# A two-layer hybrid encoder in fp32 on one core: the spare TensorE products taken out of the beginning and the router

## The chip, the cores and the metric

The kernel runs on one core of one Trainium2 chip. Its time is the device time of one execution in microseconds (us); the number of a kernel is the median of its runs. The profiled execution has a time of its own and, inside it, a span from the first to the last instruction.

## The reference

The input is 256 tokens of 1024 channels, fp32. Each of two layers mixes tokens and then channels, with an RMS norm before and after each part and a residual around it:

```python
for l in range(DEPTH):
    h = rms_norm(x, pre_mix_g[l])
    y = token_mixer(h, ...)            # w_in, Fourier branch, gated branch, w_out
    x = x + rms_norm(y, post_mix_g[l])
    h = rms_norm(x, pre_ffn_g[l])
    if l % 2 == 0:
        y = swiglu(h, ffn_w1[l // 2], ffn_w3[l // 2], ffn_w2[l // 2])
    else:
        y = moe_swiglu(h, router_w, router_b, moe_w1, moe_w3, moe_w2)
    x = x + rms_norm(y, post_ffn_g[l])
```

The mixture of experts takes, for each token, router logits over 8 experts, the two largest of them, a softmax over these two, and adds the two experts' SwiGLU outputs with these weights.

## The kernel before

**Products.** Every large weight is split into a high and a low fp32r half, and every large product is three TensorE products (high by high, low by high, high by low; lines 1284 to 1286). Weights arrive in 413 units of 1 MB each (128x2048 fp32) in a ring of six buffers `raw`; SyncE issues the loads. For each unit ScalarE writes the high half `w_hi` (line 406) and VectorE the low half `w_lo` (line 772).

**Order.** Each engine runs a program written out by hand, in order, and the engines meet by semaphores; there is no scheduler. So an instruction of TensorE holds up all that stands behind it on TensorE, whether anyone reads its result or not.

**The beginning.** SyncE loads `x` in two halves, the identity matrix, unit 0 in four quarters and then whole units. GpSimd loads one row of gains. TensorE's program is: nine products of a block of zeros in `zbuf`, which VectorE writes first (line 1759; the result, in `bank[2]`, is not read); two products that spread the row of gains over 128 partitions (line 1763; they raise `gain_ps`); two products of the identity with itself through `keep_warm` (line 1341; not read); then 16 transposes of `xn` (line 1292), four for each quarter. VectorE multiplies `x` by the gains (line 1227), quarter by quarter, as soon as `gain_ps` is raised, and each quarter releases its four transposes. ScalarE and VectorE then split the transposed quarters and the weights of unit 0, and the large products begin.

**The router.** `route()` stands between the second token mixer and the gather. The x of token tile 0 is already transposed there. `logits(0)` and `logits(2)` are small products (line 1730) for tile 0; three `keep_warm` products follow; `route_T(1)` and `route_T(3)` transpose tile 1 when VectorE has finished its x (line 833), VectorE copies the transposes (line 1259), and `logits(1)`, `logits(3)` follow. `zero_sums()` clears four banks (line 1582), three more `keep_warm` products follow, and TensorE then waits for the mask of the two chosen experts. VectorE computes it from the logits (lines 1137 to 1154). Five small products count the tokens of each expert (line 1753). VectorE turns the counts into places and writes the selection matrix `S_all` in two tiles (lines 1181 and 1182, shown as `gT_hi`, whose space it uses). Meanwhile TensorE runs seven `keep_warm` products. `gather()` waits for a tile of `S_all` and then collects the tokens in the order of the experts by 32 products (line 1560), 16 of them in its first half. The experts' products follow.

Of the kernel before, what the change touches and what calls it, by code (L numbers as in the profile page):

```python
# [7 lines left out]
P = 128  # L8
# [55 lines left out]
def build(nc, x, units_a, units_b, consts, gains, gain_ch, ln_gb, w_spatial, b_spatial, router_w, router_b, out):  # L64
    with ExitStack() as ctx:
        def sb(name, shape, dt):
            return ctx.enter_context(nc.sbuf_tensor(name, shape, dt))

        def sem(name):
            return ctx.enter_context(nc.semaphore(name))  # L70
# [13 lines left out]
        zbuf = sb("zbuf", [P, 3, NT, FW], F32)  # L84
# [8 lines left out]
        spare = sb("spare", [P, 16], F32)  # L93
# [22 lines left out]
        start = sb("start", [P, NE], F32)  # L116
# [35 lines left out]
        ident = cst[:, C_ID:C_ID + P]  # L152
# [8 lines left out]
        bank = [ctx.enter_context(nc.psum_tensor(f"bank{i}", [P, CW], F32)) for i in range(8)]  # L161
# [11 lines left out]
        first_lo = sem("first_lo")  # L173
        ident_loaded = sem("ident_loaded")
        ones_ok = sem("ones_ok")
        blank_ok = sem("blank_ok")
        gain_ps = sem("gain_ps")
        unit_landed = [sem(f"unit_landed{i}") for i in range(RAW)]
        hi_ready = sem("hi_ready")
# [578 lines left out]
        def _(dve):  # L758
# [460 lines left out]
                nc.vector.tensor_tensor(w_lo[:, 0, cols], raw[:, 0, cols], w_hi[:, 0, cols].bitcast(F32), ALU.subtract)\  # L1219
                    .then_inc(first_lo if i < 3 else lo_ready, 1)  # L1220

            nc.vector.memset(zbuf[:, 1, 0, 0:P], 0.0).then_inc(blank_ok, 1)
            nc.vector.memset(eps[:, :], RMS_EPS).then_inc(eps_ok, 1)
            dve.wait_ge(gain_ps, 1)
            for q in range(4):
# [55 lines left out]
        def _(pe):  # L1281
# [6 lines left out]
            def transposed(tensor, base, q):  # L1288

                for k in range(4):  # L1290
                    c0 = (q // 2) * CW + k * P
                    last = nc.tensor.transpose(bank[base + q][:, k * P:(k + 1) * P], tensor[:, q % 2, c0:c0 + P], ident)  # L1292
                last.then_inc(hT_ps, 1)
# [38 lines left out]
            def route_T(q):  # L1332

                pe.wait_ge(x_ready, 4 * 2 + POS[q] + 1)
                transposed(x_res, 4, q)

            def keep_warm(spare, count):

                for _ in range(count):  # L1340
                    nc.tensor.matmul(spare[:, 0:P], ident, ident, start=True, stop=True)  # L1341

            def weights(slot, k):
                cols = slice(k * CW, (k + 1) * CW)
# [211 lines left out]
            def gather():  # L1556

                def part(k, t, x):
                    last = nc.tensor.matmul(bank[k % 4][:, :], x[:, t, k * P:(k + 1) * P], S_all[:, t, :],  # L1560
                                            start=t == 0 and x is xg_hi, stop=t == NT - 1 and x is xg_lo)
                    if t == NT - 1 and x is xg_lo:
                        last.then_inc(packed_ps, 1)

                for t in range(NT):
                    pe.wait_ge(S_all_ok, t + 1)
                    pe.wait_ge(xg_h, t + 1)
                    for k in range(4):
                        part(k, t, xg_hi)
                    pe.wait_ge(xg_l, t + 1)  # L1570
                    for k in range(4):
                        part(k, t, xg_lo)
                for k in range(4, KD):
                    pe.wait_ge(packed_d if k % 2 else packed_a, (k - 4) // 2 + 1)
                    for t in range(NT):
                        part(k, t, xg_hi)
                        part(k, t, xg_lo)

            def zero_sums():

                for q in range(4):
                    nc.tensor.matmul(bank[4 + q][:, :], ident_r[0:1, :], ident_r[0:1, 1:2].broadcast_to([1, CW]),
                                     start=True, stop=True)
# [140 lines left out]
            def route():  # L1724

                def logits(q):
                    t, h = q % 2, q // 2
                    pe.wait_ge(xT_rest if t else xT_ok, h + 1)
                    for k in range(4 * h, 4 * h + 4):
                        last = nc.tensor.matmul(bank[0][:, t * NE:(t + 1) * NE], xT[:, k, t * P:(t + 1) * P], rwg[:, k, :],  # L1730
                                                start=k == 0, stop=k == KD - 1)
                    return last

                pe.wait_ge(rwg_ok, 1)
                pe.wait_ge(post_ok, 4 * 2 + 2)
                logits(0)
                logits(2)
                keep_warm(bank[2], 3)
                route_T(1)
                route_T(3)  # L1740
                logits(1)
                logits(3).then_inc(logit_ps, 1)
                pe.wait_ge(id_ok, 1)
                zero_sums()
                keep_warm(bank[2], 3)

                pe.wait_ge(cst_loaded, 16)
                pe.wait_ge(mask_ok, 1)
                pe.wait_ge(tri_ok, 1)
                tri, ones = S[:, 0, :], S[:, 1, :]  # L1750
                for col, parts in ((0, ((tri, 0),)), (1, ((ones, 0), (tri, 1))), (2, ((ones, 0), (ones, 1)))):
                    for i, (m, t) in enumerate(parts):
                        last = nc.tensor.matmul(bank[3][:, col * NE:(col + 1) * NE], m, mask[:, t, :],
                                                start=i == 0, stop=i == len(parts) - 1)
                last.then_inc(count_ps, 1)

            pe.wait_ge(blank_ok, 1)
            for _ in range(9):
                nc.tensor.matmul(bank[2][:, 0:P], zbuf[:, 1, 0, 0:P], zbuf[:, 1, 0, 0:P], start=True, stop=True)  # L1759
            pe.wait_ge(pre_loaded, 16)  # L1760
            pe.wait_ge(ones_ok, 1)
            for h in range(2):
                last = nc.tensor.matmul(bank[h][:, :], zbuf[0:1, 0, 0, 0:P], gain_pre[0:1, h * CW:(h + 1) * CW],
                                        start=True, stop=True)
            last.then_inc(gain_ps, 1)
            pe.wait_ge(ident_loaded, 16)
            keep_warm(bank[2], 2)
            for q in range(4):
                pe.wait_ge(xn_ready, q + 1)
                transposed(xn, Z[0], q)  # L1770
            mixer(0)
            dense()
            mixer(1)
            route()
            keep_warm(bank[2], 7)
            gather()
            moe_round(0)
            last_expert(0)
# [106 lines left out]
```

## Time and profile before

| | us |
|---|---|
| median of 3 runs | 1465.55 |
| lowest, highest | 1464.52, 1466.77 |
| profiled execution | 1466.36 |
| its span | 1464.4 |
| TensorE busy in the span | 1450.4 |

The profile gives, for one execution, the busy time of each engine, a chain of work followed back from the last instruction, and a timeline. In the timeline an fp32 product appears as two TensorE records, a transpose and an fp32r product as one.
### The profile page before, as it was taken

Reading aid. Unit: us, or ns where it says so; the run is one execution under the profiler, and the core shown is the slowest. Engines: PE = TensorE matmul, PEld = TensorE weight load, DVE = VectorE, ACT = ScalarE, POOL = GpSimd, SP = SyncE. Lnnn points to the kernel's source line nnn. Section 1 sums busy time; section 2 is a strip of 40 time slices with the busy share of each in tenths; the row PEclk is TensorE's granted clock in tenths of the full one; section 3 lists DMA queues with packets and bytes.
Section 4 is the critical chain, followed back from the end, with each engine's and each line's share of the span. In section 5 each row is a group of like instructions: output and inputs, shape, how many; then the busy total and the mean of one; then the engine's idle time right before and its main releaser. Section 6 shows DMA issues by size and latency. Waiting matters only on the chain.

```text
span 1464.4 us, 18374 instructions
## 1 busy us (share of the span) xinstructions
PE 1450.4 (99%) x6601; PEld 1199.1 (82%) x6601; DVE 1155.4 (79%) x892; ACT 963.7 (66%) x773; POOL 9.0 (1%) x21
## 2 busy tenths in 40 slices
PE   9999999999999999999999999999999999999997
PEld 7888888887888888888888888888888888888885
DVE  5648754557657888888988888898898888889886
ACT  5444544346445677777777777777777777778765
POOL 1000000000000000000000000000000000000000
PEclk9999999999999999999999999999999999999999
DMA  9644555555444499999999999999999999999993
GB/s 371 223 173 172 205 198 176 196 180 196 175 174 158 169 362 375 367 361 371 371 361 365 381 355 374 363 373 354 367 369 364 363 379 364 359 376 361 359 370 128
DMA packets 62796, 441.50 MB, mean 301 GB/s; under 512 B 7120, under 2 KB 7376, under 8 KB 10016
## 3 DMA queue, kind: packets, MB, share of 16 engines
q1 hardware_dynamic: 61200, 435.87, 79.2%
q0 software_dynamic: 1552, 5.03, 1.0%
q8 instruction: 29, 0.48, 0.1%
q14 instruction: 15, 0.12, 0.0%
HBM read 439.83 MB, written 1.05 MB: 301 GB/s over the span
## 4 chain that ended last, share of the span: by engine, by line
PE 97%; DVE 1%; ACT 1%; issue 0%; DVEq 0%; ACTq 0%
PE bank L1284 30%; PE bank L1286 30%; PE bank L1285 30%; PE bank L1596 2%; PE bank L1292 1%; PE bank L1560 1%; PE bank L1635 0%; PE bank L1637 0%; PE bank L1394 0%; PE bank L1405 0%; DVE w_lo L772 0%; PE bank L1341 0%; PE bank L1496 0%; DVE x_res L833 0%; PE bank L1759 0%; ACT w_hi L406 0%
## 5 line engine op out<-in xcount | busy, mean ns | idle before, releaser
L772 DVE TENSOR_TENSOR w_lo<-raw,w_hi 128x2048 fp32r<-128x2048 f32 x401 | 912.8, 2289 | 213.8 <-ACT w_hi L406 212.5
L406 ACT ACTIVATE w_hi<-raw 128x2048 fp32r<-128x2048 f32 x401 | 766.2, 1916 | 190.7 <-PE bank L1286 190.7
L1284 PE MATMUL bank<-w_hi,hT_hi 128*128 128x512 f32 x1320 | 522.1, 396 | 0.7 <-DVE hT_lo L822 0.4
L1286 PE MATMUL bank<-w_hi,hT_lo 128*128 128x512 f32 x1320 | 514.8, 390 | 0.0
L1285 PE MATMUL bank<-w_lo,hT_hi 128*128 128x512 f32 x1320 | 514.1, 389 | 0.0
L1286 PEld LDWEIGHTS bank<-w_hi,hT_lo 128*128 128x128 f32 x1320 | 247.7, 188 | 52.7
L1284 PEld LDWEIGHTS bank<-w_hi,hT_hi 128*128 128x128 f32 x1320 | 248.1, 188 | 51.2 <-DVE w_lo L772 1.7
L1285 PEld LDWEIGHTS bank<-w_lo,hT_hi 128*128 128x128 f32 x1320 | 248.3, 188 | 49.4
L1284 PE MATMUL bank<-w_hi,gT_hi 128*128 128x512 f32 x524 | 205.3, 392 | 0.0
L1286 PE MATMUL bank<-w_hi,gT_lo 128*128 128x512 f32 x524 | 204.2, 390 | 0.0
L1285 PE MATMUL bank<-w_lo,gT_hi 128*128 128x512 f32 x524 | 203.9, 389 | 0.0
L1286 PEld LDWEIGHTS bank<-w_hi,gT_lo 128*128 128x128 f32 x524 | 98.4, 188 | 20.7
L1285 PEld LDWEIGHTS bank<-w_lo,gT_hi 128*128 128x128 f32 x524 | 98.4, 188 | 19.9
L1284 PEld LDWEIGHTS bank<-w_hi,gT_hi 128*128 128x128 f32 x524 | 98.4, 188 | 19.8
L566 ACT ACTIVATE gT_hi<-bank 128x512 fp32r<-128x512 f32 x56 | 33.6, 599 | 69.6 <-PE bank L1596 69.6
L561 ACT ACTIVATE zbuf<-bank,grs 128x512 f32<-128x512 f32 x56 | 38.7, 691 | 44.2 <-PE bank L1286 44.2
L1039 DVE TENSOR_TENSOR gT_lo<-bank,gT_hi 128x512 fp32r<-128x512 f32 x56 | 38.3, 684 | 1.4 <-ACT gT_hi L566 1.4
L1035 DVE TENSOR_TENSOR zbuf<-bank,zbuf 128x512 f32<-128x512 f32 x56 | 38.3, 684 | 1.1 <-PE bank L1286 1.1
L1596 PEld LDWEIGHTS bank<-cst,zbuf 128*128 128x128 f32 x224 | 27.8, 139 | 7.2
L1596 PE MATMUL bank<-cst,zbuf 128*128 128x128 f32 x224 | 33.5, 271 | 0.0
L531 ACT ACTIVATE zbuf<-bank,rstd 128x256 f32<-128x256 f32 x22 | 9.3, 471 | 32.1 <-PE bank L1286 32.1
L772 DVE TENSOR_TENSOR tok_lo<-raw,tok_hi 128x2048 fp32r<-128x2048 f32 x11 | 25.2, 2288 | 6.5 <-ACT tok_hi L406 6.5
(187 smaller groups left out, 710.5 us busy)
## 6 DMA issues: line engine op xcount, KB each, us to landing
raw<-units_b SPq DMA_DIRECT2D x336, 1024.0 KB, 7.1
raw<-units_a SPq DMA_DIRECT2D x76, 1024.0 KB, 4.8
gain_post<-gains POOLq DMA_DIRECT2D x4, 512.0 KB, 3.9
x_res<-x SPq DMA_DIRECT2D x2, 512.0 KB, 4.8
raw<-units_a SPq DMA_DIRECT2D x4, 256.0 KB, 6.4
gain_pre<-ln_gb POOLq DMA_DIRECT2D x2, 512.0 KB, 7.5
gain_pre<-gains POOLq DMA_DIRECT2D x2, 512.0 KB, 4.4
out<-x_res SPq DMA_DIRECT2D x4, 256.0 KB, 2.3
```

Of the source, the lines that this page charges most:

```text
L406: nc.scalar.activation(home(like)[0], raw[:, like % RAW, :], ACT.Copy).then_inc(hi_ready, 1)
L561: nc.scalar.activation(silu_x, bank[0][:, :], ACT.Silu, scale=grs[:, 1:2]).then_inc(siluX_ok, 1)
L566: nc.scalar.activation(dst, bank[1][:, :].rearrange("p (f s) -> p f s", f=4), ACT.Copy).then_inc(gTx_h, 1)
L772: nc.vector.tensor_tensor(low, raw[:, like % RAW, :], high.bitcast(F32), ALU.subtract).then_inc(lo_ready, 1)
L1035: nc.vector.tensor_tensor(hid_x, bank[1][:, :], silu_x, ALU.mult).then_inc(hidX_ok, 1)
L1039: nc.vector.tensor_tensor(low, bank[1][:, :].rearrange("p (f s) -> p f s", f=4), hi.bitcast(F32), ALU.subtract).then_inc(gTx_l, 1)
L1284: nc.tensor.matmul(dst, xh, wh, start=start, stop=False)
L1285: nc.tensor.matmul(dst, xh, wl, start=False, stop=False)
L1286: return nc.tensor.matmul(dst, xl, wh, start=False, stop=stop)
L1292: last = nc.tensor.transpose(bank[base + q][:, k * P:(k + 1) * P], tensor[:, q % 2, c0:c0 + P], ident)
L1560: last = nc.tensor.matmul(bank[k % 4][:, :], x[:, t, k * P:(k + 1) * P], S_all[:, t, :], start=t == 0 and x is xg_hi, stop=t == NT - 1 and ...
L1596: last = nc.tensor.transpose(bank[1][:, f * P:(f + 1) * P], hid_x[:, f * P:(f + 1) * P], ident)
```

## The change

It leaves out all TensorE products whose result nobody reads: 9 and 2 in the beginning, 3, 3 and 7 around the router, 24 in all. The block of zeros that VectorE wrote for the first nine, and the semaphore `blank_ok`, go with them. What remains stands in the same order on every engine, and every other wait remains.

```diff
@@ VectorE, first instruction of its program
-            nc.vector.memset(zbuf[:, 1, 0, 0:P], 0.0).then_inc(blank_ok, 1)
             nc.vector.memset(eps[:, :], RMS_EPS).then_inc(eps_ok, 1)
@@ TensorE, the helper
-            def keep_warm(spare, count):
-                for _ in range(count):
-                    nc.tensor.matmul(spare[:, 0:P], ident, ident, start=True, stop=True)
@@ TensorE, route()
                 logits(0)
                 logits(2)
-                keep_warm(bank[2], 3)
                 route_T(1)
                 route_T(3)
                 logits(1)
                 logits(3).then_inc(logit_ps, 1)
                 pe.wait_ge(id_ok, 1)
                 zero_sums()
-                keep_warm(bank[2], 3)
 
                 pe.wait_ge(cst_loaded, 16)
                 pe.wait_ge(mask_ok, 1)
@@ TensorE, main sequence
-            pe.wait_ge(blank_ok, 1)
-            for _ in range(9):
-                nc.tensor.matmul(bank[2][:, 0:P], zbuf[:, 1, 0, 0:P], zbuf[:, 1, 0, 0:P], start=True, stop=True)
             pe.wait_ge(pre_loaded, 16)
             pe.wait_ge(ones_ok, 1)
             for h in range(2):
@@
             pe.wait_ge(ident_loaded, 16)
-            keep_warm(bank[2], 2)
             for q in range(4):
                 pe.wait_ge(xn_ready, q + 1)
                 transposed(xn, Z[0], q)
@@
             route()
-            keep_warm(bank[2], 7)
             gather()
```

## Rows read from the trace of the kernel before

**Rows 1.** The page, chain that ended last: shares of the span by engine.

```profile
PE 97%; DVE 1%; ACT 1%; issue 0%; DVEq 0%; ACTq 0%
```

**Rows 2.** Timeline of the beginning: start, length (us), engine, line, operation [idle, releaser].

```profile
1.07 4.21 PE L1759 MATMUL bank<-zbuf 128*128 128x128 f32 x18 [1.07 <-DVE zbuf L1222]
...
1.27 0.62 POOL L368 DMA_DIRECT2D gain_pre<-gains  x1 [0.81 <-POOLq L1879]
...
5.21 3.78 PE L1763 MATMUL bank<-gain_pre,zbuf 1*128 1x512 f32 x4
...
8.20 0.56 POOL L372 DMA_DIRECT2D ws<-w_spatial  x1 [6.12 <-DMA x_res<-x]
...
8.92 1.22 PE L1341 MATMUL bank<-cst 128*128 128x128 f32 x4
9.03 2.48 DVE L1227 TENSOR_TENSOR mix<-x_res,bank 128x512 f32<-128x512 f32 x4 [8.00 <-PE bank L1763]
...
9.93 3.62 PE L1292 MATMUL bank<-cst,mix 128*128 128x128 f32 x16
...
13.21 0.66 PE L1284 MATMUL bank<-w_hi,hT_hi 128*128 128x512 f32 x1
...
13.71 0.40 PE L1285 MATMUL bank<-w_lo,hT_hi 128*128 128x512 f32 x1
...
18.71 0.39 PE L1286 MATMUL bank<-w_hi,hT_lo 128*128 128x512 f32 x1
...
19.35 0.50 PE L1284 MATMUL bank<-w_hi,hT_hi 128*128 128x512 f32 x1 [0.25 <-DVE w_lo L772]
```

**Rows 3.** DMA issues of the first 14 us: KB each, us to landing.

```profile
gain_pre<-gains POOLq DMA_DIRECT2D x1, 4.0 KB, 3.5
```

**Rows 4.** Timeline of TensorE in the router and the gather.

```profile
470.82 1.06 PE L1730 MATMUL bank<-rwg,zbuf 128*128 128x8 f32 x8 [0.69 <-ACT zbuf L721]
471.74 0.92 PE L1341 MATMUL bank<-cst 128*128 128x128 f32 x6
472.49 1.04 PE L1292 MATMUL bank<-cst,x_res 128*128 128x128 f32 x8
473.87 1.95 PE L1730 MATMUL bank<-rwg,zbuf 128*128 128x8 f32 x16 [0.35 <-DVE zbuf L1259]
...
476.82 0.94 PE L1341 MATMUL bank<-cst 128*128 128x128 f32 x6
478.10 1.20 PE L1753 MATMUL bank<-mask,S 128*128 128x8 f32 x5 [0.34 <-issue]
479.15 3.33 PE L1341 MATMUL bank<-cst 128*128 128x128 f32 x14
482.38 2.08 PE L1560 MATMUL bank<-gT_hi,tok_hi 128*128 128x512 f32 x4
```

**Rows 5.** Timeline of VectorE in the router.

```profile
471.08 1.41 DVE L833 SCALAR_TENSOR_TENSOR x_res<-mix,rstd,x_res 128x512 f32<-128x512 f32 x2
473.12 1.29 DVE L1259 COPY zbuf<-bank 128x512 f32<-128x512 f32 x2 [0.63 <-PE bank L1292]
...
475.27 0.17 DVE L1261 COPY st<-rstd 128x2 f32<-128x2 f32 x1
475.93 0.36 DVE L1137 SCALAR_TENSOR_TENSOR lg<-bank,rstd,rb 128x8 f32<-128x8 f32 x2 [0.48 <-PE bank L1730]
...
481.57 0.75 DVE L1182 SCALAR_TENSOR_TENSOR gT_hi<-wsT,place,gT_hi 128x512 fp32r<-128x512 f32 x1
```

**Rows 6.** Windows: length, TensorE busy (count), granted clock, DMA share, GB/s.

```profile
476.00:478.00 2.00, 1.75 (x10) 0.95 0.00 0
478.00:480.00 2.00, 1.90 (x9) 0.50 0.00 0
...
484.00:486.00 2.00, 2.00 (x9) 0.84 0.00 0
```

**Rows 7.** Waits between 462 and 500 us: total, times, longest us.

```profile
PEld bank L1560 <- DVE gT_hi L1182: 0.2, 1, 0.2
```

More of the change, by code:

```diff
@@ L175, in build @@
         ones_ok = sem("ones_ok")
-        blank_ok = sem("blank_ok")
         gain_ps = sem("gain_ps")
```

## The prediction

> **What bounds the kernel now.** I read the chain that ended last first: TensorE holds 97% of it [rows 1], so a change on TensorE counts one for one unless it lies in a place where TensorE waits. The change touches only two such places, the first 19 us and the router around 471 to 487 us, and for both I read the timeline by engine, then the granted clock by windows. Everything behind the router is a dense run of products in which TensorE is the bound, so whatever is gained or lost at the gather is taken to arrive at the end undiminished.
>
> The reader should see two things. First, what was removed was not all waiting time filled up: some of it stands ahead of work that could already run. Second, TensorE runs at two levels. In the router the spare records take (472.49 - 471.74) / 6 = 0.125 us each at full clock, and from 479.15 to 482.38 14 of them take 0.231 us each, where the window grants 0.50, or 1.2 GHz [rows 4, 6]. The 18 records of the first nine products take (5.21 - 1.07) / 18 = 0.230 us [rows 2], so the kernel also begins at 1.2 GHz. It leaves that level at about 13.6 us: the first large product takes 0.50 us to the next start, and from 13.71 to 18.71 22 products take 0.227 us each [rows 2]. In the router the clock falls at about 478 - 2 x 0.05 / 0.50 = 477.8 us and is back at about 484 + 2 x 0.16 / 0.50 = 484.6 us [rows 6]. So the spare products prevented neither the slow beginning nor the fall. The question is what they do to the moments at which the clock comes back.
>
> **The beginning, work removed.** The row of gains has landed at 1.27 + 3.5 = 4.77 us [rows 2, 3], but its products start at 5.21, behind the nine. Without them they can start at 4.77 at the earliest; I take 4.9, so 0.3 us is gained (between 0 and 0.44). VectorE began at 9.03 because it waited for these products, not for x, which was there by 8.20 [rows 2]; it moves with them, to 8.73. Its first quarter is done after about 0.68 us of the 2.48 us for four, at 9.71, yet the transposes start at 9.93, since the two spare products of line 1341 begin at 8.92 and hold TensorE until then. That is 0.2 us more. The transposes then start at 9.43 in place of 9.93: 0.5 us gained, between 0.2 and 0.65. They keep their pace, (13.21 - 9.93) / 16 = 0.205 us, and the large products start at 12.7 in place of 13.2. VectorE's erased memset is ahead of its wait and is worth nothing.
>
> **The beginning, what is late next.** TensorE finished unit 0 at 18.71 + 0.23 = 18.94 and started unit 1 at 19.35, when VectorE had its low half [rows 2]. That half hangs on a chain of ScalarE and VectorE work behind the first transposes, so it comes 0.5 us earlier, at 18.85. TensorE needs 24 x 0.227 = 5.46 us for unit 0 at full clock, plus half of the time it spends at the low level. With the clock back at 13.6 as before it is through at 12.72 + 5.46 + 0.44 = 18.6, in time. From the first of the two spare products of line 1341 to the clock's return took 13.6 - 8.92 = 4.7 us; counted from the new start of the dense work, 9.43, the return is at 14.1 and TensorE is through at 18.87. Either way about 0.5 us is gained; I take **0.45**. If the first nine products, 4.14 us, had their part in the return, it slips to as late as 17.7, TensorE is through at 12.72 + 5.46 + 2.5 = 20.7, and 1.3 us is lost. These are the ends, -0.65 and +1.3.
>
> **The router, work removed.** The first three spare products run from 471.74 to 472.49 [rows 4]. The x of quarter 1 is ready about halfway through the two VectorE instructions from 471.08 to 472.49, at 471.8 [rows 5]. So the transposes of quarter 1 can run some 0.6 us earlier, VectorE's copy of them can start at 472.5 in place of 473.12, and the logits of tile 1 begin at 473.25 in place of 473.87. VectorE took the logits at 475.93, after waiting 0.48 for them; its own norm work ended at 475.27 + 0.17 = 475.44 [rows 5]. If that doesn't move at all, 0.45 us is gained; if it follows the copies, 0.6. I take 0.6. The second three spare products, from 476.82, end before TensorE waits 0.34 for the mask [rows 4], so they are covered and worth nothing. The seven from 479.15 end at 482.38; the gather was waiting there for the selection matrix too, 0.2 us [rows 7], which VectorE finished at 481.57 + 0.75 = 482.3 [rows 5]. They are covered as well. Only the 0.6 us comes through VectorE's chain: the gather starts at about 481.85 in place of 482.45.
>
> **The router, the clock.** This is the term with a price. At the low level a product takes twice its time, so TensorE's first 16 gather products, 16 x 0.227 = 3.64 us at full clock, end at start + 3.64 + half the time to the clock's return. Before: 482.45 + 3.64 + (484.6 - 482.45) / 2 = 487.2. With the seven products gone TensorE stands still from about 478.6 to 481.85, and then the return must come from the gather alone. Before, it came 484.6 - 479.15 = 5.5 us after the first of the seven. Low end: it comes at 484.6 all the same, and the gather ends at 481.85 + 3.64 + 1.4 = 486.9, 0.3 gained. High end: the whole recorded low stretch, 484.6 - 477.8 = 6.8 us, counted from the gather's start, 488.65: the gather ends at 488.9, 1.7 lost. Between them I take the nearest row, 5.5 us from the gather's start: 487.35, the end at 488.25, **1.1 us lost**.
>
> **Sum.** -0.45 + 1.1 = +0.65 us. The profiled span of 1464.4 would become 1465.05, and that execution's 1466.36 would become 1467.0; it lies 0.8 above the median of the runs, so on the median the forecast is 1465.55 + 0.65 = 1466.2. A measurement of this kernel can tell about 0.2%, 2.9 us, from no change.
>
> **Rivals.** *The clock comes back when it would have anyway* (chance 0.25). For it: eleven spare products in the beginning left TensorE at 1.2 GHz until 13.6 [rows 2], and 13 in the router did not keep it from falling. Then only removed work counts: -0.5 - 0.3 = -0.8, 1464.8 us. Against it: the return at 484.6 stands behind the seven.
>
> *Transposes do not bring the clock back* (0.12). Then the return in the beginning has to wait for the large products: 12.72 + 4.7 = 17.4, unit 0 ends at 12.72 + 5.46 + 2.35 = 20.5, 1.2 late, and with the router's 1.1 the sum is +2.3, 1467.85 us. Against it: what ran in the 3.3 us before 13.21 were 16 transposes, and the clock returned 0.4 us later [rows 2]. The Trainium skill, TensorE: Matmul & The Clock Gate, Part 4, says that the full clock doesn't engage for transposes; by that rule this rival would be the forecast, and the trace speaks against the rule unless the spare products ahead of the transposes had done the work.
>
> *The clock falls sooner in the router, the slower end* (0.10). The first three spare products fill the only time between the logits of tile 0 and the transposes of tile 1. Without them the clock may be at 1.2 GHz from 471.9 on. A small record then takes (479.15 - 478.10) / 5 = 0.21 us in place of 1.95 / 16 = 0.12 [rows 4]: 16 logit records cost 1.5 us and eight transposes some 0.8, all on the way to the mask. The gather starts at 484.15, and with the long return of 6.8 us it ends at 484.15 + 3.64 + 3.4 = 491.2, 4.0 us late. With the beginning's 0.45 that is +3.55, 1469.1 us, slower by more than can be told from nothing. It decides if the fall comes before 473.9; if it comes after the logits, nothing of it is left but the forecast's own term.
>
> **How the numbers follow.** Forecast 0.48, the rivals 0.25, 0.12 and 0.10, and 0.05 for what I don't see, a little over half of it slower. All but the last rival stay within 2.9 us, so same is 0.85, slower 0.12, faster 0.03. For the range, I take the second case and the third and some 1 us for the spread of the three runs (1464.52 to 1466.77): 1463.6 to 1468.6. The last rival is left out.
>
> **What would show it.** Right: the gain products start near 4.9, the transposes near 9.4, unit 1 near 18.9; in the router the logits are taken near 475.3, the gather starts near 481.9, and the granted clock is 0.50 until about 487. Wrong: a first product after 13.71 that still takes 0.43 us (the beginning's return slipped); a granted clock below 1.00 around 472 (last rival); a gather at 0.227 us by 484.6 (first rival). It would also be wrong if a delay at the gather did not reach the end, because something other than TensorE ended the experts' products.

## The result and the profile after

| | before | after |
|---|---|---|
| median, 20 runs each, us | 1466.10 | 1468.37 |
| lowest, highest | 1464.18, 1467.83 | 1467.84, 1469.43 |
| profiled execution | 1466.36 | 1468.37 |
| its span | 1464.4 | 1466.2 |

The ratio is 1.0018, with an interval of 1.0012 to 1.0024: the kernel is slower by about 2.3 us by the medians (2.6 by the ratio), where +0.65 was forecast. The sign and the range held; the size did not. The range held narrowly: its upper end is 1468.6.

The beginning, TensorE's timeline of the kernel after (start us, length us, engine, line, operation, count):

```profile
4.77 3.77 PE L1750 MATMUL bank<-gain_pre,zbuf 1*128 1x512 f32 x4 [4.77 <-DMA gain_pre<-gains]
9.42 3.65 PE L1290 MATMUL bank<-cst,mix 128*128 128x128 f32 x16 [0.87 <-DVE mix L1225]
12.72 0.69 PE L1282 MATMUL bank<-w_hi,hT_hi 128*128 128x512 f32 x1
13.25 0.39 PE L1283 MATMUL bank<-w_lo,hT_hi 128*128 128x512 f32 x1
13.48 0.39 PE L1284 MATMUL bank<-w_hi,hT_lo 128*128 128x512 f32 x1
...
18.86 0.50 PE L1282 MATMUL bank<-w_hi,hT_hi 128*128 128x512 f32 x1 [0.21 <-DVE w_lo L771]
```

This is as forecast, row for row against [rows 2]: the gain products start at 4.77 in place of 5.21, the transposes at 9.42 in place of 9.93, the large products at 12.72 in place of 13.21. The first one takes 0.53 us to the next start and the second 0.23, so the clock is back at about 13.2, and unit 1 starts at 18.86 in place of 19.35. In this pair of executions the beginning gained 0.49 us.

The router, TensorE's timeline of the kernel after:

```profile
468.71 0.96 PE L1722 MATMUL bank<-rwg,zbuf 128*128 128x8 f32 x8
...
471.41 1.32 PE L1290 MATMUL bank<-cst,x_res 128*128 128x128 f32 x8
472.85 2.58 PE L1722 MATMUL bank<-rwg,zbuf 128*128 128x8 f32 x16
475.36 2.07 PE L1574 MATMUL bank<-ident_r 1*128 1x512 f32 x4
477.71 1.20 PE L1743 MATMUL bank<-mask,S 128*128 128x8 f32 x5 [0.28 <-issue]
481.98 2.08 PE L1552 MATMUL bank<-gT_hi,tok_hi 128*128 128x512 f32 x4 [3.07 <-DVE gT_hi L1181]
...
492.38 0.39 PE L1282 MATMUL bank<-w_hi,hT_hi 128*128 128x512 f32 x1
```

And its windows of 2 us (TensorE busy, granted clock, DMA share, GB/s):

```profile
472.00:474.00 2.00, 1.87 (x15) 1.00 0.60 217
474.00:476.00 2.00, 2.00 (x10) 0.50 0.00 0
...
486.00:488.00 2.00, 2.00 (x7) 0.59 0.27 41
```

The 0.47 us of lead (468.71 against 469.18 below) is still there when the router begins. The transposes run earlier, as forecast, 471.41 against 472.49, and so do the logits of tile 1, 472.85 against 473.87 [rows 4]. But the clock is at 0.50 from 474.0 on, not from 477.8, and the 16 logit records take (475.36 - 472.85) / 16 = 0.157 us each. The gather starts at 481.98 against 482.38: the whole difference is the lead from the beginning, and nothing is left of the router's 0.6. The clock is back at 486 + 2 x 0.41 / 0.50 = 487.6, so it was low for 13.7 us in place of 6.8.

How that difference travels, first three places of the kernel before:

```profile
469.18 0.96 PE L1730 MATMUL bank<-rwg,zbuf 128*128 128x8 f32 x8
...
491.21 0.39 PE L1284 MATMUL bank<-w_hi,hT_hi 128*128 128x512 f32 x1
```

```profile
1455.38 0.39 PE L1637 MATMUL bank<-hT_lo,ST 128*128 128x512 f32 x1
```

and its output, on SyncE's queue, followed by the last product and the output of the kernel after:

```profile
1459.69 2.32 SPq L358 DMA_DIRECT2D out<-x_res  x4
```

```profile
1456.49 0.39 PE L1629 MATMUL bank<-hT_lo,ST 128*128 128x512 f32 x1
```

```profile
1460.80 2.91 SPq L357 DMA_DIRECT2D out<-x_res  x4
```

The experts' first product is 492.38 - 491.21 = 1.17 us late, and the last product of the kernel is 1.11 us late. A delay at the gather does reach the end. The last 0.6 us of the difference of spans, 1.8, is the four output DMAs, which took 2.91 us to issue in place of 2.32. That is no constant effect of the change: over all traces below this figure lies between 2.32 and 2.97 with the nine first products and between 2.32 and 3.15 without them.

A small part of the loss lies outside the span. The time of an execution exceeds its span by 1.88 to 2.07 us in every recorded run that has the nine products (E2, E5, E7, E8, E11, E12 and the kernel before beside them), and by 2.14 to 2.33 in every run that lacks them (the kernel after, E1, E3, E4, E6, E9, E10). The means differ by 0.27 us. No trace shows what fills this time.

So one pair of traces explains 1.1 of the 2.3 us, and the time outside the span some 0.3. The rest had to be found.

### The profile page after: what moved, and what is told of

The parts are those of the page before. It is cut to its first block, busy times and chain, and to the rows that moved or that the text cites. A ratio compares the mean times of both kernels' runs of the same rounds, so it can differ in the third digit from the quotient of the medians.

```text
span 1466.2 us, 18278 instructions
## 1 busy us (share of the span) xinstructions
PE 1444.2 (99%) x6553; PEld 1191.9 (81%) x6553; DVE 1155.5 (79%) x891; ACT 963.5 (66%) x773; POOL 9.0 (1%) x21
## 4 chain that ended last, share of the span: by engine, by line
PE 96%; DVE 2%; ACT 1%; issue 0%; DMA 0%; DVEq 0%; ACTq 0%; POOLq 0%
PE bank L1282 30%; PE bank L1284 30%; PE bank L1283 30%; PE bank L1588 2%; PE bank L1552 1%; PE bank L1290 1%; PE bank L1627 0%; PE bank L1629 0%; PE bank L1397 0%; PE bank L1386 0%; DVE w_lo L771 0%; PE bank L1488 0%; DVE x_res L832 0%; PE bank L1750 0%; ACT w_hi L405 0%
```

## The experiments

Each kernel was timed beside the kernel before on one chip; "ratio" is against those runs. E1 to E4, E5 to E8 and E9 to E12 are three groups on three chips, beside 33, 27 and 33 runs of the kernel before. Low clock in the router is read from a window of 30 us, 465 to 495, as 60 x (1 - granted clock), to within 0.3 us. The numbers of such a line are the length, the busy time (count) of PE, PEld, DVE, ACT and POOL, the granted clock, the DMA share and the GB/s. A window before the first recorded change of clock reads 1.00 whatever the engine did, so in the beginning the pace of the products decides.

### The two halves, and one part of the router put back at a time

**E1, the beginning alone.** The router keeps its 13 products.

```diff
-            nc.vector.memset(zbuf[:, 1, 0, 0:P], 0.0).then_inc(blank_ok, 1)
-            pe.wait_ge(blank_ok, 1)
-            for _ in range(9):
-                nc.tensor.matmul(bank[2][:, 0:P], zbuf[:, 1, 0, 0:P], zbuf[:, 1, 0, 0:P], start=True, stop=True)
-            keep_warm(bank[2], 2)
```

> Only the 11 spare products of the beginning are left out; the router's 13 stay. Theory A (the beginning is a pure gain, and the whole loss is the router's clock): the products of unit 0 start near 12.7 us and TensorE stays about 0.5 us ahead to the end; the clock falls once in the router for about 6.8 us; the median is 0.5 us below the kernel before. Rival (the nine products have a part in the clock's first return, which one changed trace did not show by luck): first return after 16 us and 1 us or more above the kernel before.

Measured: 1467.24 us (11 runs) against 1465.87 (33), ratio 1.0010 (1.0001 to 1.0019). Theory A is wrong about its own half: leaving out the beginning's products loses time. The profiled execution is the longest of the eleven, 1469.39 us. In its beginning the large products start at 12.73, as expected, but they stay at the low clock until about 15.3, each 0.42 us to the next start:

```profile
13.73 0.63 PE L1284 MATMUL bank<-w_hi,hT_lo 128*128 128x512 f32 x1
14.15 0.63 PE L1282 MATMUL bank<-w_hi,hT_hi 128*128 128x512 f32 x1
...
19.51 0.39 PE L1282 MATMUL bank<-w_hi,hT_hi 128*128 128x512 f32 x1
```

Unit 1 starts at 19.51, later than the 19.35 of the kernel before, so nothing is left of the half microsecond of removed work. TensorE in the router:

```profile
472.44 1.63 PE L1290 MATMUL bank<-cst,x_res 128*128 128x128 f32 x8
474.01 3.58 PE L1728 MATMUL bank<-rwg,zbuf 128*128 128x8 f32 x16
477.52 2.07 PE L1580 MATMUL bank<-ident_r 1*128 1x512 f32 x4
479.52 1.65 PE L1339 MATMUL bank<-cst 128*128 128x128 f32 x6
480.82 1.21 PE L1751 MATMUL bank<-mask,S 128*128 128x8 f32 x5
481.89 3.33 PE L1339 MATMUL bank<-cst 128*128 128x128 f32 x14
484.88 1.86 PE L1558 MATMUL bank<-gT_hi,tok_hi 128*128 128x512 f32 x4
```

```profile
465.00:495.00 30.00, 29.21 (x138) 25.08 (x138) 22.54 (x52) 18.88 (x30) 0.53 (x1) 0.77 0.25 88
```

The clock was low for 60 x 0.23 = 13.8 us although all 13 spare products were there. At the low clock the logits take (477.52 - 474.01) / 16 = 0.22 us each, and the second three spare products, which were covered in [rows 4], stand from 479.52 to 480.82 with no wait between them and the count. VectorE had taken the logits at 477.70:

```profile
477.70 0.36 DVE L1136 SCALAR_TENSOR_TENSOR lg<-bank,rstd,rb 128x8 f32<-128x8 f32 x2 [1.86 <-PE bank L1728]
```

The count begins 480.82 - 477.70 = 3.1 us after that, where it was 478.10 - 475.93 = 2.2 us in the kernel before. So the spare products themselves delay it by 0.9 us at the low clock. The gather starts at 484.88, 2.5 us later than before.

**E2, the router alone.** The beginning keeps its 11.

```diff
                 logits(2)
-                keep_warm(bank[2], 3)
...
                 zero_sums()
-                keep_warm(bank[2], 3)
...
             route()
-            keep_warm(bank[2], 7)
```

> Only the router's 13 spare products are left out; the beginning is as before. Theory A: low clock in the router for 10 to 14 us in place of 6.8, the gather's first half ends about 1.6 us later, and the median is 2.2 to 2.8 us above the kernel before, about 0.5 us more than with the whole change. Rival (the loss has to do with where the beginning leaves everything, since both together shift the router by 0.5 us): within 0.5 us of the kernel before.

Measured: 1466.61 us (11 runs), ratio 1.0006 (0.9997 to 1.0015); less than theory A wanted. But its trace shows the beginning as no trace had shown it until then:

```profile
5.22 2.35 PE L1761 MATMUL bank<-gain_pre,zbuf 1*128 1x512 f32 x4
...
8.35 3.16 PE L1292 MATMUL bank<-cst,mix 128*128 128x128 f32 x16
...
17.63 0.39 PE L1284 MATMUL bank<-w_hi,hT_hi 128*128 128x512 f32 x1
```

```profile
5.00:14.00 9.00, 8.86 (x34) 5.90 (x33) 6.39 (x11) 4.96 (x9) 3.71 (x7) 0.81 0.98 361
465.00:495.00 30.00, 25.85 (x107) 21.05 (x107) 21.72 (x54) 17.75 (x30) 0.53 (x1) 0.72 0.25 88
```

The gain products take 2.35 us in place of 3.78 [rows 2]: the clock came back at about 6.0 us, while they ran, 0.8 us behind the nine products. The transposes start at 8.35 in place of 9.93, and unit 1 at 17.63 in place of 19.35, 1.7 us earlier. (The clock then fell once more, between 9.4 and 12.8, which the first window's 0.81 shows.) The beginning is the same code as in the kernel before. In the router the clock was low for 16.8 us.

This gave **theory B**: the moments at which the clock comes and goes are not fixed by the program; in part of the executions the nine products bring it back at about 6 us and are worth 1.7 us, in the others they cost 0.4 to 0.5. (The second figure is that of the first pair of traces; E1's trace does not show it.) The one profiled execution of the kernel before was of the second kind.

**E3 and E4, parts of the router put back into the kernel after.**

```diff
# E3
                 logits(2)
+                keep_warm(bank[2], 3)
# E4
             route()
+            keep_warm(bank[2], 7)
```

> The changed kernel with only the three products between the logits of tile 0 and the transposes of tile 1 put back. Theory A1 (these three hold off the fall of the clock): the clock falls near 477 as before, the logits' 16 records keep 0.12 us each, but the return stays late, near 487.5: about 0.6 us below the changed kernel. Theory A2 (only the seven matter): the fall stays at 474 and the three add their own 0.4 to 0.7 us: at or above the changed kernel.

> The changed kernel with only the seven products ahead of the gather put back. Theory A2 (the seven bring the return forward): low clock from 474 to about 484.5, the gather's first half ends near 486.6, about 1.5 us less than with the whole change; the median is 0.5 to 0 us below the kernel before. Theory A1 (the three and three hold off the fall, and the seven add little): low until 487.5 still, time as the changed kernel.

Measured: E3 1468.70 us, ratio 1.0019 (1.0010 to 1.0028); E4 1467.92, ratio 1.0011 (1.0002 to 1.0020). Windows of E3 and of E4:

```profile
465.00:495.00 30.00, 24.92 (x117) 20.77 (x116) 22.12 (x52) 18.80 (x30) 0.53 (x1) 0.77 0.25 88
```

```profile
465.00:495.00 30.00, 28.92 (x130) 24.13 (x128) 23.19 (x54) 18.81 (x30) 0.53 (x1) 0.77 0.25 88
```

The first three alone leave the loss where it is: low for 13.8 us, in two pieces, the first from 471.2, so they did not hold off the fall as theory A1 had it. With the seven the return came at 486.2 in place of 487.6 or 489.5 of the kernel after, and the median lies 0.8 us below E3's. Theory A2 had wanted a return near 484.5 and a median at or below the kernel before's, which is at least 2.0 us less than was measured. The intervals of E3 and E4 overlap, so the times only lean towards the seven. The traces are clearer on the return: over all of them, those of the later experiments included, it comes between 483.0 and 486.4 in the nine with the seven products (twelve in E8) and between 487.3 and 489.5 in the five without.

### Testing theory B

**E5, the kernel before once more**, and **E6, without the nine alone** (the diff of E1 without its last line).

> The kernel before, unchanged, in a second profiled execution. Theory B (the instants at which the clock comes and goes differ from one execution to the next, and with them what the nine products of the beginning are worth): the first return is not at 13.6 us again but anywhere between 6 and 16, the fall and the return in the router shift by up to some 3.5 us, and the span differs from 1464.4 by up to 2 us. Rival (the instants are fixed by the program): 13.6, 477.8 and 484.6 again within 0.3 us.

> Only the nine products of zeros are left out; the two of line 1341 and the router's 13 stay. Theory B (in part of the executions the nine bring the clock back at about 6 us, which puts unit 1 at 17.6 in place of 19.4): 1.0 to 1.5 us above the kernel before in the median, lowest runs no lower than 1465.5, and the return in the profile at 12 us or later. Rival (the two products matter): within 0.4 us of the kernel before.

E5 gave a span of 1464.7 us and 1466.75 us for its one execution. The starts of the beginning were those of the first execution to 0.01 us, with the clock's fall in the router at 478.2. By itself this run could not tell the theories apart, and the shift of 0.4 us is little more than the rival allowed. Low clock in the router as before:

```profile
465.00:495.00 30.00, 28.52 (x147) 24.01 (x146) 24.27 (x54) 19.46 (x31) 0.53 (x1) 0.89 0.26 88
```

E6 gave 1466.55 us (11 runs), ratio 1.0005 (0.9996 to 1.0014), or 0.4 us by the medians and 0.7 by the ratio. That is less than theory B's 1.0 to 1.5, and the median alone does not tell it from nothing. The return came at about 12.2, as expected ("12 us or later"), and before the first large product, which takes only 0.31 us to the next start:

```profile
12.67 0.47 PE L1282 MATMUL bank<-w_hi,hT_hi 128*128 128x512 f32 x1
12.98 0.40 PE L1283 MATMUL bank<-w_lo,hT_hi 128*128 128x512 f32 x1
```

Its lowest run speaks for theory B: 1465.67. In E1, its repetition below and E6, none of 34 runs is below 1465.67 us, while 41 of the 93 runs of the kernel before that stood beside these experiments are below 1465.7. What vanishes with the nine are the lowest times.

**E7, ones in place of zeros.**

```diff
-            nc.vector.memset(zbuf[:, 1, 0, 0:P], 0.0).then_inc(blank_ok, 1)
+            nc.vector.memset(zbuf[:, 1, 0, 0:P], 1.0).then_inc(blank_ok, 1)
```

> The kernel before with the nine products computed on ones in place of zeros. Theory B with the data without effect: same median within 0.5 us. Rival (products of zeros count less towards the clock's return than others): the return comes early more often, 0.7 us or more below the kernel before.

Measured: 1466.09 us, ratio 1.0001 (0.9992 to 1.0010): zeros and ones show no difference. The profiled execution had the early return, and unit 1 started at 17.35:

```profile
5.00:14.00 9.00, 8.86 (x37) 6.44 (x36) 6.77 (x12) 5.15 (x9) 3.71 (x7) 0.81 0.97 370
```

**E8, more spare work in the router.**

```diff
                 zero_sums()
-                keep_warm(bank[2], 3)
+                keep_warm(bank[2], 5)
...
             route()
-            keep_warm(bank[2], 7)
+            keep_warm(bank[2], 12)
```

> The kernel before with more spare products in the router: 5 in place of the second 3, and 12 in place of the 7. Theory C (the router loses by the fall of the clock; enough spare work holds it): no fall or a low stretch under 4 us, the gather's first half about 1 us earlier, 1 us below the kernel before. Rival (the clock falls in the stretch of the logits whatever stands behind it, and at the low clock 12 products end 2.3 us after the selection matrix is ready): 1 to 2.5 us above the kernel before.

Measured: 1467.30 us, ratio 1.0009 (1.0000 to 1.0018). The rival is right: 1.1 us by the medians. TensorE in the router, and the windows:

```profile
471.85 1.95 PE L1730 MATMUL bank<-rwg,zbuf 128*128 128x8 f32 x16 [0.35 <-DVE zbuf L1259]
...
477.04 5.47 PE L1341 MATMUL bank<-cst 128*128 128x128 f32 x24
482.16 1.57 PE L1560 MATMUL bank<-gT_hi,tok_hi 128*128 128x512 f32 x4
```

```profile
5.00:14.00 9.00, 8.86 (x37) 6.52 (x36) 6.77 (x12) 5.17 (x9) 3.72 (x7) 0.81 1.01 376
465.00:495.00 30.00, 28.86 (x155) 25.14 (x154) 23.31 (x55) 19.28 (x31) 0.53 (x1) 0.89 0.27 88
```

The clock was low for 6.6 us as with the 13, and the 24 records of the twelve products reach to 482.16. The logits of tile 1 began 2.0 us earlier than before, thanks to an early return in the beginning, but the gather began only 0.2 us earlier. Too much spare work is work on the path.

**E9, E10, E11: the whole change and its two halves again**, beside one set of 33 runs of the kernel before (median 1466.05). The diffs are those above.

> The changed kernel once more, in another profiled execution and beside the same runs as the two halves that follow. Theory B: no early return in the beginning (first return at 12 us or later), low clock in the router for 10 us or more, 2.0 to 2.6 us above the kernel before. Rival (the first result was a draw of the clock's instants): within 1.2 us of the kernel before.

> Only the beginning's 11 products left out, again. Theory B: the products cost 0.5 us where the clock returns late and gain 1.7 where it returns near 6 us; if 4 in 10 executions are of the second kind the mean rises by 0.4 to 0.5 us. Rival (the beginning carries most of the loss, as its first run, 1.4 us, suggests): 1.2 us or more.

> Only the router's 13 products left out, again. Theory B: about 1.7 us above the kernel before, from a low stretch of 10 to 17 us; with the beginning's half it adds up to the whole. Rival: 0.7 us, as its first run says.

| | median us | ratio (interval) | first run's ratio |
|---|---|---|---|
| whole change (E9) | 1469.43 | 1.0022 (1.0013 to 1.0031) | 1.0018 |
| beginning alone (E10, E1) | 1467.88 | 1.0009 (1.0000 to 1.0017) | 1.0010 |
| router alone (E11, E2) | 1467.35 | 1.0010 (1.0001 to 1.0018) | 1.0006 |

The halves cost 1.4 and 1.2 us (mean of two ratios times 1466) and add up to 2.6; the whole costs 2.9 by the same reckoning. So each half carries about half of the loss. Each of these intervals reaches 1.3 us to either side, so the split is rough. The whole change came out above the 2.0 to 2.6 us of E9's expectation. For the beginning in E10 theory B's 0.4 to 0.5 us was too low, and the rival there, 1.2 us or more, is what was measured; for the router in E11 1.5 us by the ratio is near theory B's 1.7.

E11 and E2 are the same kernel. Here is TensorE's beginning in E11, to be held against E2's rows:

```profile
5.21 3.78 PE L1761 MATMUL bank<-gain_pre,zbuf 1*128 1x512 f32 x4
...
9.94 3.62 PE L1292 MATMUL bank<-cst,mix 128*128 128x128 f32 x16
```

The same program has its gain products in 3.78 us here and in 2.35 there, and its transposes at 9.94 and 8.35. So the moments of the clock differ without any difference of code; that part of theory B is shown. That the nine products are what makes the early return possible rests on which traces have one: three of six with the nine (E2, E7, E8) and none of seven without them, where the clock is back between 12.2 and 15.3. Windows in the router, E9 and then E11:

```profile
465.00:495.00 30.00, 25.96 (x110) 21.23 (x109) 22.05 (x50) 18.45 (x30) 0.53 (x1) 0.72 0.24 88
```

```profile
465.00:495.00 30.00, 25.75 (x114) 20.69 (x113) 22.95 (x53) 18.80 (x30) 0.53 (x1) 0.77 0.26 88
```

The kernel after has 16.8 us of low clock in this execution and had 13.7 in the first. Its beginning differs from the first trace too:

```profile
13.71 0.63 PE L1284 MATMUL bank<-w_hi,hT_lo 128*128 128x512 f32 x1
14.14 0.63 PE L1282 MATMUL bank<-w_hi,hT_hi 128*128 128x512 f32 x1
...
19.34 0.39 PE L1282 MATMUL bank<-w_hi,hT_hi 128*128 128x512 f32 x1
```

A product takes 0.43 us to the next start, the clock is back at about 15.0, and unit 1 starts at 19.34, where the kernel before has 19.35. The 0.49 us of lead in the first trace was a draw of the clock as well.

**E12, fourteen products in the beginning.**

```diff
-            for _ in range(9):
+            for _ in range(14):
```

> The kernel before with 14 products of zeros in the beginning in place of nine. Theory B (the longer dense stretch brings the clock back early in every execution): first return by 7.5 us; the gain products start near 7.5 and take half their time, so the transposes start near 10.1 and unit 1 near 19; all executions alike, within 0.5 us of the kernel before, and none as low as 1464.5. Rival (an early return needs more than a longer stretch): returns still at 12 us or later in part of the executions, transposes near 12, 2 us or more above the kernel before.

Measured: 1466.21 us, ratio 1.0002 (0.9993 to 1.0011), with single runs from 1464.27 to 1467.80. TensorE's beginning:

```profile
6.85 1.98 PE L1763 MATMUL bank<-gain_pre,zbuf 1*128 1x512 f32 x4
...
9.61 3.63 PE L1292 MATMUL bank<-cst,mix 128*128 128x128 f32 x16
```

The gain products took half their time, so the clock was back before them, as expected; the 28 records of the fourteen products, 0.206 us each in place of 0.230, put the return at about 6.2. But the gain products had waited behind the fourteen until 6.85, so the transposes start at 9.61, only 0.3 us ahead of [rows 2]. The median is the kernel before's. That all executions would be alike, and none as low as 1464.5, was wrong: the spread is 3.5 us.

No version tried here beats the kernel before.

## Why the prediction was right and wrong

**Work removed in the beginning: right as far as the large products, and by luck behind them.** Forecast: gain products at 4.9, transposes at 9.43, unit 1 near 18.9. Measured in the first trace: 4.77, 9.42, 18.86. In E9's, of the same kernel, 4.77 and 9.41 hold, but unit 1 starts at 19.34. Of the seven traces without the nine products three have unit 1 at 18.86 to 18.93 (the first, E3 and E6) and four at 19.34 to 19.51 (E9, E10, E4 and E1), where all of the gain is gone.

**The term of the beginning, -0.45 us: wrong, and the larger error.** The step that failed reads "So the spare products prevented neither the slow beginning nor the fall". That was true of one execution. The chance that the nine products have a part in the clock's return was priced as an end of a range, and as a delay of the return seen in that trace, while the larger effect is an earlier return in other executions. The delay exists as well: the prediction's own sign of being wrong, "a first product after 13.71 that still takes 0.43 us", stands in E9's trace, 13.71 to 14.14. Measured: about +1.4 us by the two runs of that half. What I could have read: the profiled execution, 1466.36, lay 0.8 us above the median of three runs and 1.8 above the lowest, and I treated this as an offset, not as a sign that there are two kinds.

How often is the early kind? An early return also leaves a second low stretch in the record, 3.4 us between 9.4 and 12.8 in E2, and lowers the mean granted clock of the execution by 0.001. Of the 93 runs of the kernel before, 32 have a mean clock of 0.995, as both its profiled executions have, with a median of 1466.6 us; 41 have 0.994, as E8's trace has, with a median of 1464.7. That these 41 are the early kind is argued from the clock and the times; only three traces with the beginning's nine products (E2, E7, E8) show the early return directly, against three that don't. The 20 others, from 0.990 to 0.993, are not placed. If the nine gain 1.7 us in about half of the executions and lose 0.4 in the others, that is some 0.7 in the mean, an estimate, and 0.7 is what E6 measured by the ratio for the nine alone; 0.3 of E6's figure lies outside the span.

The remaining 0.7 us of the beginning's half is the difference between E6 and the pair E1 and E10, and these kernels differ only in the two products of line 1341. E1's and E10's traces, 13 spare products in the router and all, show the clock back at 15.3 and 15.1 in the beginning, its fall in the router at 472.7 and 472.4, a low stretch of 13.8 us there and a gather at 484.9. E6's trace shows 12.2, 476.4, 6.8 us and 482.0. The profiled executions of E1 and E10, 1469.39 and 1469.37 us, are the longest of their kernel. Runs above 1467.2 us are 15 of 23 in E1 and E10, 2 of 11 in E6 and 11 of 93 in the kernel before. This leans towards the two products, which may keep such long executions rare by an earlier return in the beginning; the border of 1467.2 was chosen afterwards, and only one trace of E6 exists, so it is not shown. No run leaves out the two products alone.

**The router's 0.6 us of work removed: the mechanism right, nothing left of it.** The logits of tile 1 began 1.0 us earlier, half of it the lead, but the clock fell at 474.0 and they took 0.157 us a record in place of 0.12. VectorE's part began 0.4 us earlier, which is the lead. The prediction held this against the change in its last rival only, for a fall before 473.9, and took the fall at 477.8 for its own case.

**The clock's return in the router: right.** Forecast 487.35, 5.5 us behind the gather's start; measured 487.6 in the first trace and 489.5 in E9's. Counted from the gather's start the five traces without the seven products show 5.2 to 6.2 us; E9's is late in time because its gather starts at 483.3. Behind a gather that began at 481.98, the formula "start + 3.64 + half the time to the return" gives 488.4; VectorE took the first half's results at 488.1. The term was +1.1 us at the experts' first product and came out at +1.17 in the pair. But the 1.17 has the lead of the beginning in it and the 1.1 has not: against the router's own start the delay is 1.17 + 0.47 = 1.6, and the 0.5 us between is the removed work that was not gained. By the times the router's half costs 1.2 us, next to the forecast's 1.1, but not by the forecast's path: in the two traces of that half the clock fell 3.5 and 7.6 us sooner than the forecast took it, at 474.3 (E11) and 470.2 (E2). That the sizes agree is luck.

**A delay at the gather reaches the end: right.** 1.17 us at the experts' first product, 1.11 at the last product.

**The rivals.** "The clock comes back when it would have anyway" is refuted: 487.6 against 484.6. "Transposes do not bring the clock back" would have had the return at 17.4; it came at 13.2, half a microsecond after the large products began, in a beginning without any spare product. In the other traces without the nine it came between 12.2 (E6, before any large product, with two spare products ahead of the transposes) and 15.3, never at 17.4. The Trainium skill, TensorE: Matmul & The Clock Gate, Part 4, says that the full clock doesn't engage for transposes; the first trace and E6's speak against it. "The clock falls sooner" was the nearest, at 474.0 in the first trace and 472.4 in E9's, with 4.0 us priced for a fall at 471.9; its chance of 0.10 was too low.

## What to carry to other kernels

One profiled execution shows one draw of the clock. Before a spare product is called useless because the trace shows no effect of it, compare the profiled time with the spread of the runs, and take several profiles: here a whole second kind of execution, 1.9 us faster, was missing from the trace. And where work is called covered, work out its length at the low clock too, because a product that is covered at 2.4 GHz can stick out at 1.2 GHz (E1: 0.9 us).

## What the runs showed of the hardware

The same program had its clock back at 6.0 us in one execution (E2) and at 13.5 in another (E11), after the same instructions. Products of zeros and of ones showed no difference in this (E7: an early return at 5.2 us with ones, ratio 1.0001). One DMA issue of SyncE for the output took 1.3 us in the trace after, where the longest of the four before took 0.6; the span ended later by about as much.

An execution takes 0.27 us more outside its span in every kernel here that begins without the nine products and their block of zeros (2.14 to 2.33 us against 1.88 to 2.07).
